# A two-layer diffusion step: the last quarter of the tokens in two eighths, part of the last norm on GpSimd, and four tiles made together

**Trace summary.** One profiled execution on the slowest core, in us unless ns is written; L12 is line 12 of the kernel. 1 busy time (PEld: TensorE's weight loads), 2 busy tenths in 40 slices (PEclk: granted clock), 3 DMA queues, 4 the chain that ended last, 5 costly groups with the idle time before them and its releaser, 6 DMA issues.

```text
span 468.1 us, 9174 instructions; the slowest of 8 cores (465.7 to 468.1 us)
## 1 busy us (share of the span) xinstructions
PE 427.6 (91%) x2947; PEld 235.4 (50%) x2996; DVE 317.6 (68%) x515; ACT 247.3 (53%) x385; POOL 99.5 (21%) x198
## 2 busy tenths in 40 slices
PE   0659989999999999999999899999999999999992
PEld 0224455645454566565554344644444556665581
DVE  1348407958766899986437617558776999985486
ACT  0810039441328888886336967131328878885452
POOL 0640020531614122224202000000504222221000
PEclk9979989999999999999999999999999999999997
DMA  6999999999499899999858964255381999999036
GB/s 204 222 166 172 173 186 163 161 189 152 84 152 166 143 176 214 168 184 179 140 91 151 149 128 91 35 145 82 59 153 25 189 191 178 196 172 159 1 129 232
DMA packets 118751, 69.66 MB, mean 149 GB/s; under 512 B 104220, under 2 KB 106908, under 8 KB 117040
## 3 DMA queue, kind: packets, MB, share of 16 engines
q0 software_dynamic: 11760, 32.29, 43.5%
q1 hardware_dynamic: 106512, 36.73, 39.9%
q10 hardware_dynamic: 432, 0.04, 0.1%
HBM read 69.35 MB, written 6.82 MB: 163 GB/s over the span
## 4 chain that ended last, share of the span: by engine, by line
PE 73%; DMA 14%; DVE 4%; issue 3%; ACT 3%; POOL 2%; SPq 1%; DVEq 0%; ACTq 0%; POOLq 0%
PE psS L479 17%; PE psO L628 9%; DMA ring<-w_in 9%; PE psS L641 8%; PE psS L607 7%; PE psS L602 7%; PE psO L479 4%; PE psS L557 3%; DMA xT_s<-xT 2%; DMA work<-work 2%; PE psS L523 2%; PE psS L335 2%; PE psS L549 2%; PE psO L509 1%; PE psS L509 1%
## 5 line engine op out<-in xcount | busy, mean ns | idle before, releaser
L1184 DVE TENSOR_SCALAR_CACHE_REDUCE work<-psS 128x1536 f32<-128x1536 f32 x64 | 111.9, 1755 | 17.2 <-ACT work L849 7.2
L479 PE MATMUL psS<-hT,ring 128*128 128x512 bf16 x430 | 102.2, 382 | 2.1 <-ACT hT L769 1.2
L849 ACT ACTIVATE work<-work,lowest 128x1536 bf16<-128x1536 f32 x52 | 81.4, 1567 | 2.9 <-DVE work L1184 2.6
L607 PE MATMUL psS<-krall,qrT 68*128 68x512 bf16 x192 | 72.9, 379 | 1.3 <-issue 0.5
L602 PE MATMUL psS<-knT,qnT 128*128 128x512 bf16 x176 | 66.7, 379 | 2.2 <-DVE work L1184 2.1
L479 PEld LDWEIGHTS psS<-hT,ring 128*128 128x128 bf16 x440 | 42.4, 98 | 51.9 <-issue 4.6
L628 PE MATMUL psO<-work,hT 128*128 128x256 bf16 x384 | 47.1, 272 | 0.8 <-DMA work<-work 0.7
L628 PEld LDWEIGHTS psO<-work,hT 128*128 128x128 bf16 x384 | 37.1, 97 | 13.3 <-issue 3.1
L641 PE MATMUL psS<-mixT,ring 128*128 128x512 bf16 x170 | 39.0, 379 | 0.4
L1430 POOL TENSOR_TENSOR work<-work,mixT 128x256 f32<-128x256 f32 x32 | 21.5, 671 | 76.7 <-ACT work L856 76.7
L806 ACT ACTIVATE mixT<-psS,bias 128x512 bf16<-128x512 f32 x13 | 8.5, 689 | 49.4 <-DVE bias L947 40.7
(11 more groups left out here) (198 smaller groups left out, 669.1 us busy)
## 6 DMA issues: line engine op xcount, KB each, us to landing
ring<-w_in POOLq DMA_DIRECT2D x9, 1024.0 KB, 13.5
work<-w_mod POOLq DMA_DIRECT2D x27, 256.0 KB, 9.4
xT_s<-xT SPq DMA_DIRECT2D x8, 512.0 KB, 11.3
ring<-w_out POOLq DMA_DIRECT2D x4, 1024.0 KB, 10.8
mslot<-w_mod POOLq DMA_DIRECT2D x13, 256.0 KB, 12.0
ring<-w_in POOLq DMA_DIRECT2D x4, 512.0 KB, 11.9
ckvT_out<-work SPq DMA_DIRECT2D x4, 512.0 KB, 5.3
yT<-xT_s SPq DMA_DIRECT2D x4, 512.0 KB, 2.9
```

What stands on the lines that cost most here:

```text
L479: ins = e.matmul(psG[b], slot[:, k * w + off:k * w + off + 128], hT[:, k, hsl(half)], start=(k == 0), stop=(k == 7))
L607: ins = e.matmul(psG[b], qrT[h][0:68, t * 128:(t + 1) * 128], krall[0:68, c * 512:(c + 1) * 512], start=False, stop=True)
L849: e.activation(out=prob[u % 5], in_=ssb[u % 2], func=AF.Exp, scale=-1.0, bias=lowest[:, u % 4:u % 4 + 1], accum_out=sums[:, u % 4:u % 4 + ...
L1184: e.tensor_scalar(out=ssb[u % 2], in0=psS[u % 2][:, :], scalar1=1.0, scalar2=None, op0=ALU.mult, op1=ALU.min, accum_out=lowest[:, u % 4:u ...
```

**Starting point.**

| | before |
|---|---|
| time, median of 3 (us) | 470.78 (469.97 to 470.81) |
| profiled execution: time, span of its slowest core (us) | 469.74, 468.1 |
| spans of the 8 cores (us) | 465.7 to 468.1 |
| mean granted TensorE clock of the cores | 0.979 to 0.985 |
| busy share: TensorE (PE), VectorE (DVE), ScalarE (ACT), GpSimd (POOL) | 91%, 68%, 53%, 21% |
| chain that ended last, by engine | PE 73%, DMA 14%, DVE 4% |

**Reference program.**

```python
def mixer_layer(x, mod, ...):
    shift, scale, gate = jnp.split(mod, 3, axis=-1)
    h = rmsnorm(x, g_norm) * (1.0 + scale[:, None]) + shift[:, None]
    u = h @ w_in                      # 1024 -> 2752 columns, of which cq is 384, ckv 256
    cq, ckv_raw, kr, g_mla, px, g_pool, cb, cc, ch, g_conv = jnp.split(u, offs, axis=-1)
    q = rmsnorm(cq, g_q) @ w_uq       # attention with 4 heads, 512 cached keys for the samples
    ckv = rmsnorm(ckv_raw, g_kv)
    ...                               # attention, pooling mixer, gated convolution
    mixed = concatenate([silu(g_mla) * attn, silu(g_pool) * pool, silu(g_conv) * conv], axis=-1)
    return x + gate[:, None] * (mixed @ w_out), ckv, kr

# two layers (DEPTH = 2), then
y = rmsnorm(x, g_final)
```

**Patch.** The last quarter of the tokens (q = 3) becomes two eighths of 128 tokens (q = 3 and 4), each with its own tiles, residuals, squares, sum, factor, norm and stores. In all three of these pieces GpSimd makes the last norm of row blocks 0 to 2 in two instructions (gain, then factor), and VectorE that of blocks 3 to 7; VectorE's order of the norms between the residuals changes too. Of the last eighth, two of the four stores are issued by ScalarE and two by SyncE. In the second layer a fourth tile (ckv 0, first half) is made together with the three cq tiles, ahead of `xstat` instead of behind it. The diff, cut:

```diff
+TOGETHER = [("cq", 0), ("cq", 1), ("cq", 2), ("ckv", 0)]
+
+
+LAST = [(2, 512, 256), (3, 768, 128), (4, 896, 128)]
+
+POOL_FINAL = (0, 1, 2)
+
+
+def last_cols(q):
+    return next(slice(c0, c0 + n) for i, c0, n in LAST if i == q)
...
             def win_together(l, half):
 
                 slot, w = ring[win_slot(l, 0)], WIN_LOADS[0][1]
-                frees = [banks.take(("cq", l, idx, half)) for idx in range(3)]
+                frees = [banks.take((kind, l, idx, half)) for kind, idx in TOGETHER]
                 for k in range(8):
-                    for idx in range(3):
-                        off = CHUNK["cq", idx][1]
-                        b, free = frees[idx]
+                    for (kind, idx), (b, free) in zip(TOGETHER, frees):
+                        off = CHUNK[kind, idx][1]
                         for s, v in at("pe", free, ("win", l, 0)) if k == 0 else []:
                             e.wait_ge(s, v)
                         for s, v in at("pe", ("h", l, k, half)):
@@ -495,7 +506,7 @@
                         ins = e.matmul(psG[b], slot[:, k * w + off:k * w + off + 128], hT[:, k, hsl(half)],
                                        start=(k == 0), stop=(k == 7))
                         if k == 7:
-                            ins.then_inc(sig("pe_win", ("cq", l, idx, half), ("win used", l, 0)), 1)
+                            ins.then_inc(sig("pe_win", (kind, l, idx, half), ("win used", l, 0)), 1)
...
-                        if l > 0 and step[1] == "cq" and step[3] == 0:
-                            if step[2] == 0:
+                        if l > 0 and step[1:3] in TOGETHER and step[3] == 0:
+                            if step[1:3] == TOGETHER[0]:
                                 win_together(l, 0)
                         elif l > 0 or step[1:] not in OPENING:
                             win(l, *step[1:])
...
+                cols = last_cols(q)
...
-                    ins = e.matmul(psG[b][:, 0:256], slot[:, k * 512 + mm * 128:k * 512 + (mm + 1) * 128],
-                                   mixT[:, k, q * 256:(q + 1) * 256], start=(k == 0), stop=(k == 7))
+                    ins = e.matmul(psG[b][:, 0:cols.stop - cols.start], slot[:, k * 512 + mm * 128:k * 512 + (mm + 1) * 128],
+                                   mixT[:, k, cols], start=(k == 0), stop=(k == 7))
                 ins.then_inc(sig("pe_out", ("wo", DEPTH - 1, oc, "q", q)), 1)
...
+                cols = last_cols(q)
...
-                    ins = e.matmul(psG[b][:, 0:256], ones[:, :], sqx[1][:, c, (q - 2) * 256:(q - 1) * 256],
+                    ins = e.matmul(psG[b][:, 0:cols.stop - cols.start], ones[:, :],
+                                   sqx[1][:, c, cols.start - 512:cols.stop - 512],
                                    start=(c == 0), stop=(c == 7))
                 ins.then_inc(sig("pe_stat", ("st", DEPTH, "q", q)), 1)
...
-                    for q in (2, 3):
+                    for q in (2, 3, 4):
                         for oc in range(8):
                             last_wout(q, oc)
-                            if oc == (1 if q == 2 else 3):
-                                last_stat(0 if q == 2 else 2)
-                    last_stat(3)
+                            if oc == (1 if q == 2 else 4):
+                                last_stat(0 if q == 2 else q - 1)
+                    last_stat(4)
...
             def last_square(c, q):
                 for s, v in at("act", ("res", DEPTH - 1, c, "q", q), ("wo", DEPTH - 1, 7, 0)):
                     e.wait_ge(s, v)
-                e.activation(out=sqx[1][:, c, (q - 2) * 256:(q - 1) * 256], in_=xT[:, c, q * 256:(q + 1) * 256],
+                cols = last_cols(q)
+                e.activation(out=sqx[1][:, c, cols.start - 512:cols.stop - 512], in_=xT[:, c, cols],
                              func=AF.Square).then_inc(sig("a_sq", ("sq", DEPTH, c, "q", q)), 1)
 
             def last_rstd(q):
                 tile = ("st", DEPTH, "q", q)
-                out = rs[0][:, q * 256:(q + 1) * 256]
+                cols = last_cols(q)
...
-                    for c in range(3):
-                        last_square(c, 3)
-                    last_rstd(2)
-                    for c in range(3, 8):
-                        last_square(c, 3)
-                    last_rstd(3)
+                    for q in (3, 4):
+                        for c in range(4):
+                            last_square(c, q)
+                        last_rstd(q - 1)
+                        for c in range(4, 8):
+                            last_square(c, q)
+                    last_rstd(4)
+
+                    for c in (0, 2):
+                        for s, v in at("act", ("y", c, 4), ("y", c + 1, 4)):
+                            e.wait_ge(s, v)
+                        e.dma_start(out=dr["yT"][c * 128:(c + 2) * 128, last_cols(4)].rearrange("(a p) t -> p a t", a=2),
+                                    in_=xT[:, c:c + 2, last_cols(4)]).then_inc(sig("youta", "y stored by act", by=16), 16)
...
             def last_residual(q, oc):
                 name = ("wo", DEPTH - 1, oc, "q", q)
-                cols = slice(q * 256, (q + 1) * 256)
+                cols = last_cols(q)
                 for s, v in at("dve", name, ("modT", DEPTH - 1, 16 + oc)):
                     e.wait_ge(s, v)
-                e.scalar_tensor_tensor(out=xT[:, oc, cols], in0=psG[banks.of[name]][:, 0:256],
+                e.scalar_tensor_tensor(out=xT[:, oc, cols], in0=psG[banks.of[name]][:, 0:cols.stop - cols.start],
                                        scalar=modT[:, DEPTH - 1, 16 + oc:17 + oc], in1=xT[:, oc, cols],
                                        op0=ALU.mult, op1=ALU.add).then_inc(
                     sig("d_res", ("free", name), ("res", DEPTH - 1, oc, "q", q)), 1)
 
             def final(c, q):
 
-                cols = hsl(0) if q == 0 else slice(q * 256, (q + 1) * 256)
...
                     for oc in range(8):
                         last_residual(3, oc)
-                        if oc < 4:
-                            final(oc + 4, 0)
-                        elif oc < 6:
-                            final(oc - 4, 2)
-                    for c in range(2, 8):
-                        final(c, 2)
-                    for c in range(8):
-                        final(c, 3)
+                        if oc % 2 == 0:
+                            final(oc // 2 + 4, 0)
+                    for oc in range(8):
+                        last_residual(4, oc)
+                        if oc in (0, 2, 3, 4, 6):
+                            final({0: 3, 2: 4, 3: 5, 4: 6, 6: 7}[oc], 2)
+                    for q in (3, 4):
+                        for c in (3, 4, 5, 6, 7):
+                            final(c, q)
...
+            def final(c, q):
+
+                cols = last_cols(q)
+                for s, v in at("pool", ("sq", DEPTH, c, "q", q), "const B"):
+                    e.wait_ge(s, v)
+                e.tensor_scalar(out=xT[:, c, cols], in0=xT[:, c, cols], scalar1=small["g_finalT"][:, c:c + 1], scalar2=None,
+                                op0=ALU.mult).then_inc(sig("p_y", ("gain", c, q)), 1)
+
+            def final_by_rms(c, q):
+                cols = last_cols(q)
+                for s, v in at("pool", ("gain", c, q), ("rs", "last", q)):
+                    e.wait_ge(s, v)
+                e.tensor_tensor(out=xT[:, c, cols], in0=xT[:, c, cols], in1=rs[0][:, cols],
+                                op=ALU.mult).then_inc(sig("p_y", ("y", c, q)), 1)
...
+            for q, _, _ in LAST:
+                for c in POOL_FINAL:
+                    final(c, q)
+                for c in POOL_FINAL:
+                    final_by_rms(c, q)
...
-            for q in (0, 2, 3):
-                cols = hsl(0) if q == 0 else slice(q * 256, (q + 1) * 256)
-                for c in range(0, 8, 2):
-                    for s, v in at("sp", ("y", c + 1, q)):
+            for q in (0, 2, 3, 4):
+                cols = hsl(0) if q == 0 else last_cols(q)
+                for c in (0, 2, 4, 6) if q < 4 else (4, 6):
+                    for s, v in at("sp", ("y", c, q), ("y", c + 1, q)):
                         e.wait_ge(s, v)
                     e.dma_start(out=dr["yT"][c * 128:(c + 2) * 128, cols].rearrange("(a p) t -> p a t", a=2),
                                 in_=xT[:, c:c + 2, cols]).then_inc(sig("yout", "y stored", by=16), 16)
-            for s, v in at("sp", "y stored", ("ckvo", DEPTH - 1, 0), ("ckvo", DEPTH - 1, 1), ("kro", DEPTH - 1)):
+            for s, v in at("sp", "y stored", "y stored by act", ("ckvo", DEPTH - 1, 0), ("ckvo", DEPTH - 1, 1), ("kro", DEPTH - 1)):
```

More of the change, by code:

```diff
@@ L754, in last_rstd @@
                 tile = ("st", DEPTH, "q", q)
-                out = rs[0][:, q * 256:(q + 1) * 256]
+                cols = last_cols(q)
+                out = rs[0][:, cols]
                 for s, v in at("act", tile):
                     e.wait_ge(s, v)
```

(2 more changed lines are left out.)

**Forecast.** TensorE was taken to bound the start of layer two and VectorE the end of the kernel. 470.8 + 1.7 (start of layer two) - 0.5 (end) = 472.0 us, 8 times in 10 within 469.9 to 473.6.

**Effect.** Change in run time: +1.6%.

| | before | after |
|---|---|---|
| time, median (us) | 470.79 | 478.50 |
| ratio to before, 95% interval | | 1.016 (1.0142 to 1.0178) |
| spans of the 8 cores in the profiled execution (us) | 465.7 to 468.1 | 473.1 to 476.8 |
| first tile of the last output projection starts, mean of 8 cores (us) | 440.3 | 442.9 |
| from there to the end of the span (us) | 26.2 to 26.9 | 32.3 on every core |

The change made the kernel 1.6% slower, about 7.5 us. The last two rows cut the loss in two: on the mean of the cores 2.5 us are lost before the last output projection starts, and 5.7 us (32.3 less the mean of 26.6) after it.

What follows compares the result with a forecast made beforehand.

Steps and rivals of the forecast that it cites:

- the credit at the end: At the kernel's end: VectorE done about 0.6 us sooner, smaller last stores on two queues; 0.5 us credited.
- VectorE's own sum: After the last residual: GpSimd takes off 2.4 us, eighths add 1.8 us, VectorE ends about 0.6 us sooner.
- TensorE's tiles of 128 columns: At the end: about 0.075 us a matmul, some 5 us per eighth, which may take back part of the gain.
- The start of layer two: Fourth tile ahead of the sums of squares: no wait to fill, TensorE waits longer for second-half h; 1.7 us charged.
- The finer last pieces: At the end, strongest opposing case: with GpSimd's share 2.5 us shorter, kernel 469.2 us; over 0.2% faster given 0.18.

**Why the prediction was wrong.**

**The main cause: the program ends with a DRAIN of GpSimd that lasts until 7.4 us after its last instruction.** As long as GpSimd's last work lay 34 us ahead of the end, this was hidden; the change gives GpSimd the last norms, its last instruction ends at 469.10, the DRAIN at 476.5, and the span at 476.8, while the last store had landed by 471.7. Adding nothing but one copy of two columns on GpSimd behind the last norm to the kernel before brought it from 470.8 to 475.31 us. Taking GpSimd out of the last two eighths of the changed kernel brought it from 478.50 to 474.02, with the time from the first tile of the last projection to the end back at 26.4 to 26.8 us from 32.3.

**The step that failed** was the credit at the end: "VectorE ends about 0.6 us sooner", and with it 0.5 us off. It took VectorE and the stores for all that can end the kernel. Moving work to an idle engine was priced by what it takes off VectorE alone; GpSimd's own time and the end of the program on that engine were put at nothing. The end became 5.7 us longer instead of 0.5 shorter: 4.6 us by which GpSimd's DRAIN outlasts the stores, and 1.1 us by which the stores land later, since GpSimd's norms end 1.1 us behind VectorE's. The number was there to be read: the trace before holds GpSimd's DRAIN of 8.1 us at 433.5 us. That the kernel came out slower, as was thought likelier than not, is owed for the larger part to a cause that the forecast did not have.

**VectorE's own sum was off too, by less.** A norm of 128 columns was estimated at 0.27 us. Where GpSimd stays out of the eighths it took just that (16 in 4.27 us); beside GpSimd's norms it took 0.36 (10 in 3.63 us). So VectorE ended 23.5 us after the first tile of the last projection instead of 23.2 before, 0.3 later and not 0.6 sooner. Ten norms at 0.27 us would have taken 0.9 us less, an estimate that brings back the forecast of 0.6 sooner. The Trainium skill (SBUF — State Buffer, "SBUF: two separate sides") says that VectorE and GpSimd share a pair of ports under an exclusive lock, taken also by a VectorE instruction with two SBUF inputs against a GpSimd instruction that reads SBUF, and that the other one blocks meanwhile. The norms have two such inputs, and 0.36 against 0.27 us agrees with it, though no run here shows the lock itself, and four of VectorE's five norms of 256 columns still took 0.47 to 0.48 us each in the stretch in which GpSimd worked, 0.48 before.

**TensorE's tiles of 128 columns** were no danger: 48 matmuls in 2.84 us, 0.059 each, where 0.075 had been allowed.

**The start of layer two: mechanism right, size short.** The forecast was that the fourth tile has no wait to fill, that it puts the sums of squares 1.8 us later, and that TensorE waits as much longer for the second half of h, the modulated row blocks that those sums lead to; 1.7 us were charged. The trace has 257.00 for 255.30, 267.10 for 265.40 and 267.24 for 265.55, 1.7 us at each step. Missed was TensorE's clock. In the longer wait TensorE does one matmul every 0.70 us, in seven gaps instead of four, and on some cores the granted clock falls from 2.4 to 1.2 GHz late in it or just behind it: seven or eight matmuls at 0.43 us instead of 0.22, another 1.6 us (32 matmuls took 8.83 us instead of 7.28). The stretch from 262 to 275 us has a granted clock below 1.00 on 9 of the 24 cores in three runs with four tiles, and on none of the 24 in three runs with three. So the fourth tile brings the fall; that it does so through the longer wait is inferred, as no run lengthened the wait in another way. The mean loss is 2.5 us: in the changed kernel the last projection started 3.4 us later than before on the mean of the four cores whose clock fell and 1.6 us on the other four. Since the time is that of the slowest core, a fall on a few cores counts. The fourth tile alone, in the kernel before, took 474.13 us (ratio 1.0051); taking it out of the changed kernel brought 476.12.

**The finer last pieces** had a way to win 2.5 us in the forecast, by hiding norm and store of all but the last 128 columns. With GpSimd out of the eighths, the end took as long as before the change. The smaller last stores landed 2.1 us after VectorE's last norm instead of 3.2, but with two eighths in place of a quarter VectorE's last norm ended 1.0 us later: what the pieces won at the stores they lost on VectorE.

**What to carry to other kernels.**

Before giving a last piece of work to an idle GpSimd, look at its DRAIN in the trace: how long it runs on behind the engine's last instruction, and how far ahead of the end it is over. Here GpSimd's share has to stop some 7.5 us before the last store lands. Work that is put ahead of a reduction which a whole engine will wait for can be paid twice: once in the wait, 1.7 us here, and on TensorE again where the clock falls with it, 1.6 us here.

**What the runs showed of the hardware.**

- GpSimd's DRAIN at the end of the program ended 7.43 to 7.44 us after its last instruction on every core of the six kernels: behind a copy of 0.18 us (465.99 to 473.43), behind norms of 128 columns (469.10 to 476.54) and of 256 columns (465.59 to 473.02). VectorE's was 1.3 to 2.2 us long and hid behind the stores, SyncE's 7 to 13 ns. What GpSimd waits for in it, no run shows.
- The granted clock fell although TensorE was never quite idle: it did one matmul every 0.70 us, and only some cores of the same program lost their clock; four cores of the changed kernel had the same seven gaps and kept it. The Trainium skill (TensorE: Matmul & The Clock Gate, "Part 1: The HAM clock gate (the "warmup" mystery)") names two levels, 1.2 and 2.4 GHz; matmuls 0.43 us apart instead of 0.22 agree.
- On GpSimd the one-input gain of 128 columns was slower than the two-input product: six in 4.2 us against six in 2.7 us, mostly beside VectorE's work. Of 256 columns the gain took 0.92 us and the product 1.05 us on average.
